# Softmax of an attention step: maximum subtracted and sums taken on VectorE, one exponential over four blocks on ScalarE

## The edit

The maximum is no longer negated and handed to the exponential as its bias. VectorE subtracts it from all four blocks with one instruction of 580 columns, ScalarE takes one exponential of 580 columns with neither bias nor accumulator, and VectorE sums the four blocks with a second reduction before the reciprocal. Two semaphores are added.

```diff
             def exps(n):
-                st = stat[:, n % 2]
                 act.wait_ge(nm_ready, n + 1)
-                for k in range(4):
-                    p = s_all[:, n % 2, k, 0:KEYS]
-                    last = nc.scalar.activation(p, p, ACT.Exp, bias=st[:, 0, k:k + 1], accum_out=st[:, 1, k:k + 1])
-                last.then_inc(es_ready, 1)
+                p = s_all[:, n % 2, :, :]
+                nc.scalar.activation(p, p, ACT.Exp).then_inc(es_ready, 1)
...
                 dve.wait_ge(s_evac, n + 1)
-                v.tensor_reduce(st[:, 0, 0:4], s_all[:, n % 2, :, 0:KEYS], AX_X, ALU.max, negate=True).then_inc(nm_ready, 1)
+                v.tensor_reduce(st[:, 0, 0:4], s_all[:, n % 2, :, 0:KEYS], AX_X, ALU.max).then_inc(max_ready, 1)
+                dve.wait_ge(max_ready, n + 1)
+                v.tensor_tensor(s_all[:, n % 2, :, :], s_all[:, n % 2, :, :], st[:, 0, 0:4].unsqueeze(2).to_broadcast([P, 4, KEYS]), ALU.subtract).then_inc(nm_ready, 1)

             def normed(n):
                 st = stat[:, n % 2]
                 dve.wait_ge(es_ready, n + 1)
+                v.tensor_reduce(st[:, 1, 0:4], s_all[:, n % 2, :, 0:KEYS], AX_X, ALU.add).then_inc(den_ready, 1)
+                dve.wait_ge(den_ready, n + 1)
                 v.reciprocal(st[:, 2, 0:4], st[:, 1, 0:4]).then_inc(rd_ready, 1)
```

More of the change, by code:

```diff
@@ L211, in trunk_program @@
         hn_sq, hn_sum, qn_step = sem("hn_sq"), sem("hn_sum"), sem("qn_step")
-        s_full, s_evac, nm_ready, es_ready, rd_ready, pn_ready = sem("s_full"), sem("s_evac"), sem("nm_ready"), sem("es_ready"), sem("rd_ready"), sem("pn_ready")
+        s_full, s_evac, nm_ready, es_ready, rd_ready, pn_ready, max_ready, den_ready = sem("s_full"), sem("s_evac"), sem("nm_ready"), sem("es_ready"), sem("rd_ready"), sem("pn_ready"), sem("max_ready"), sem("den_ready")
         pt_full, pw_evac, pm_evac, o_full = sem("pt_full"), sem("pw_evac"), sem("pm_evac"), sem("o_full")
```

## The program it belongs to

```python
def softmax_with_sink(logits, sink):
    sink_col = jnp.broadcast_to(sink, logits.shape[:-1] + (1,))
    probs = jax.nn.softmax(jnp.concatenate([logits, sink_col], axis=-1), axis=-1)
    return probs[..., :-1]
...
    s_band = jnp.einsum('bnqhgd,bnshd->bhgnqs', qr, kb)
    s_band = s_band - slopes[:, :, None, None, None] * dist
    s_band = jnp.where(valid, s_band, NEG_INF)
    s_meta = jnp.einsum('bnqhgd,bmhd->bhgnqm', qr, km)
    probs = softmax_with_sink(jnp.concatenate([s_meta, s_band], axis=-1), sink[None, :, :, None, None, None])
    o_real = (jnp.einsum('bhgnqm,bmhd->bnqhgd', probs[..., :N_META], vm)
              + jnp.einsum('bhgnqs,bnshd->bnqhgd', probs[..., N_META:], vb))
```

## Where the time went without the edit

| | before |
|---|---|
| median of 3 runs (lowest to highest) | 2009.18 us (2006.87 to 2009.38) |
| profiled execution, its own time | 2009.5 us |
| profiled execution, span | 2007.7 us |
| TensorE (PE) busy | 1970.2 us, 98% |
| VectorE (DVE) busy | 978.9 us, 49% |
| ScalarE (ACT) busy | 609.8 us, 30% |
| granted TensorE clock, mean | 0.978 |

### Profiler output for the unedited kernel

The page is one execution under the profiler, slowest core; times in us unless marked ns, Lnnn a source line. Parts: engine busy times, 40 slices in busy tenths (PEclk is TensorE's granted clock), DMA queues, the critical chain, the costliest instruction groups (busy, mean ns, idle before and its releaser), DMA issues.

```text
span 2007.7 us, 34488 instructions
## 1 busy us (share of the span) xinstructions
PE 1970.2 (98%) x14135; PEld 1847.7 (92%) x14135; DVE 978.9 (49%) x1099; ACT 609.8 (30%) x715; POOL 334.7 (17%) x517
## 2 busy tenths in 40 slices
PE   7999999999989999999999999999999999999999
PEld 7999999899979999999999999999777778888887
DVE  5444367764556444344554433445565554443443
ACT  5222222342223222222342222224354332222222
POOL 2888889501021000000000000000000000000000
PEclk9999999999989999999999999999987699999999
DMA  6332444444323332332243333322310033324323
GB/s 171 84 94 79 132 157 132 154 111 141 123 69 84 84 84 79 110 84 81 74 118 84 85 89 100 84 80 88 104 43 22 22 105 84 94 85 114 84 74 94
DMA packets 328443, 189.70 MB, mean 94 GB/s; under 512 B 7224, under 2 KB 322904, under 8 KB 327864
## 3 DMA queue, kind: packets, MB, share of 16 engines
q1 hardware_dynamic: 323280, 166.81, 29.8%
q0 software_dynamic: 4768, 21.89, 3.4%
q10 hardware_dynamic: 328, 0.07, 0.0%
HBM read 175.66 MB, written 11.89 MB: 93 GB/s over the span
## 4 chain that ended last, share of the span: by engine, by line
PE 93%; DVE 3%; ACT 2%; issue 1%; ACTq 0%; DVEq 0%
PE ps L655 85%; PE ps L940 2%; PE ps L904 1%; PE ps L976 1%; PE ps L998 1%; DVE wl L1285 1%; ACT arena L1238 1%; PE ps L1000 1%; PE ps L950 1%; PE ps L696 0%; PE ps L794 0%; DVE arena L1616 0%; PE ps L795 0%; PE ps L796 0%; PE ps L987 0%
## 5 line engine op out<-in xcount | busy, mean ns | idle before, releaser
L655 PE MATMUL ps<-xh,wh 128*128 128x264 f32 (+1 forms) x2704 | 619.5, 300 | 0.3 <-DVE t_a L1338 0.2
L655 PE MATMUL ps<-xl,wh 128*128 128x264 f32 (+1 forms) x2704 | 619.1, 300 | 0.0
L655 PE MATMUL ps<-xh,wl 128*128 128x264 f32 (+1 forms) x2704 | 617.8, 299 | 0.0
L1285 DVE TENSOR_TENSOR wl<-raw,wh 128x2048 fp32r<-128x2048 f32 x174 | 419.6, 2411 | 162.8 <-ACT wh L1036 162.8
L655 PEld LDWEIGHTS ps<-xh,wh 128*128 128x128 f32 x2704 | 432.1, 188 | 17.6 <-issue 0.7
L655 PEld LDWEIGHTS ps<-xl,wh 128*128 128x128 f32 x2704 | 430.9, 188 | 15.6 <-issue 0.2
L655 PEld LDWEIGHTS ps<-xh,wl 128*128 128x128 f32 x2704 | 430.6, 188 | 15.0
L1036 ACT ACTIVATE wh<-raw 128x2048 fp32r<-128x2048 f32 x174 | 331.5, 1905 | 222.4 <-PE ps L655 211.3
L655 PE MATMUL ps<-act_h,wh 128*128 128x264 f32 (+1 forms) x1456 | 344.8, 305 | 7.8 <-DVE wl L1285 4.9
L655 PE MATMUL ps<-act_l,wh 128*128 128x264 f32 (+1 forms) x1456 | 344.3, 304 | 0.0
L655 PE MATMUL ps<-act_h,wl 128*128 128x264 f32 (+1 forms) x1456 | 343.5, 304 | 0.0
(11 more groups left out here) (257 smaller groups left out, 1207.9 us busy)
## 6 DMA issues: line engine op xcount, KB each, us to landing
raw<-in_ff_w_gate SPq DMA_DIRECT2D x88, 512.0 KB, 4.0
raw<-in_ff_w_up SPq DMA_DIRECT2D x88, 512.0 KB, 5.2
raw<-in_ff_w_down SPq DMA_DIRECT2D x64, 384.0 KB, 3.7
raw<-in_ff_w_down SPq DMA_DIRECT2D x64, 320.0 KB, 3.4
arena<-ssm_tables POOLq DMA_DIRECT2D x4, 2392.0 KB, 9.3
raw<-in_even_w_in SPq DMA_DIRECT2D x16, 512.0 KB, 4.8
raw<-in_attn_w_qkv SPq DMA_DIRECT2D x12, 512.0 KB, 4.2
ssm_tables<-arena POOLq DMA_DIRECT2D x8, 512.0 KB, 3.0
```

Source lines behind the costliest of these rows:

```text
L655: last = nc.tensor.matmul(ps[:, 2 * pair + hf, 0:nh], w[:, slot, b * P:(b + 1) * P], x[:, k0 + k, c0 + hf * nh:c0 + (hf + 1) * nh], start= ...
L1285: v.tensor_tensor(wl[:, c % 2, :], raw[:, c % 2, :], wh[:, c % 2, :].bitcast(F32), ALU.subtract).then_inc(wl_ready, 1)
```

## A guess before measuring

The prediction took the kernel as bound by TensorE, the change acting only in 16 attention turns. Seven loop-paced turns added 3.9 us and some seven TensorE-paced turns about 1 us, together about 5 us: 2014 us, range 2008 to 2021 us.

## Measured

The edit hardly moved the run time (+0.42%).

The kernel after takes 2015.95 us (median of 6 runs, 2014.36 to 2017.21) against 2006.76 us (median of 6 runs, 2006.21 to 2009.38). The ratio is 1.0042, with a 95% interval of 1.003 to 1.0054: slower by 0.42%, which is 6 to 11 us. The profiled execution took 2017.21 us, with a span of 2015.4 us, 7.7 us more than before.

What follows compares the result with a forecast made beforehand.

Steps and rivals of the forecast that it cites:

- The main cause: Attention turns paced by the VectorE and ScalarE loop: VectorE gains 1.6 us, ScalarE gives back 1.05 us a turn.
- The estimates scaled from 512 to 580 columns: Attention turns: from 589 ns and 692 ns at 512 columns, about 0.65 us for the exponential, 0.78 us for the subtraction.
- The growth of a turn: Attention turns where the VectorE and ScalarE loop sets the pace: each grows by about 0.55 us.
- The step that missed: Attention: the loop paces seven of 16 turns, 3.9 us in all; in most of the second half the chain stays on TensorE.
- at most 0.2 us more a turn: Some seven turns paced by TensorE at its lower clock, about 5.8 us each: the loop's 6.0 us adds about 1 us.
- the clock may fall at other places: TensorE's granted clock: its falls may move, by some microseconds either way; query turns cost more at the lower clock.
- The rival of the prediction: Attention: TensorE hides VectorE's 1.6 us, high output starts 1 us earlier in seven turns; about 2002 us; faster: chance 0.11.

## Looking back

### Why the prediction was right, and where a step missed

**The direction and its cause.** Forecast were 2014 us (2008 to 2021) and slower; measured are 2015.95 us against 2006.76 us before, a ratio of 1.0042 (1.003 to 1.0054). The main cause is the one forecast. The starts of the 16 low outputs, the last thing that VectorE writes for a step, cut the attention into 15 turns; the first half, turns 1 to 8, also holds query work. In these turns VectorE and ScalarE work in one serial loop (low output, copy, division, scaling, maximum, exponential, high output), and the change puts 1.60 us more on VectorE and takes only 1.02 us from ScalarE (1.71 - 0.69). The chain after runs through that loop, and one late turn of it takes 6.08 us where it took 5.51 us. The runs show both halves: with the one exponential alone the kernel took 2001.2 us against 2007.66 us before, with VectorE's subtraction and sum and four exponentials without bias 2024.7 us, and with the change less its subtraction 2005.42 us, a ratio to before of 0.9981 to 1.0. So without the subtraction the change is about level with before, and the subtraction makes the loss.

**What was luck in the number.** The forecast added 5 us to 2009.18 us, the median of the three runs known by then; over six runs the kernel before takes 2006.76 us. The measured growth is 9.2 us by the medians and 6.52 us in the profiled attention. That 2014 us came within 2 us of 2015.95 us owes 2.4 us to the higher start.

**The sizes of the terms.** The estimates scaled from 512 to 580 columns held: 0.65 us forecast (in strict proportion 589 ns give 0.67 us) and 0.69 us measured for the exponential, 0.78 and 0.77 us for the subtraction, 0.76 and 0.75 us for the sum. The growth of a turn was forecast as 0.55 us and was 0.54 to 0.58 us in turns 3, 7 and 9 to 11, where the loop paced the turn both before and after; turns 1 and 2 grew by 1.15 us together, and so did 5 and 6. For an exponential without a pointer operand the Trainium skill, page "ScalarE: Activation LUTs", section "What ACT_TABLE_LOAD costs", gives 186 ns and 0.833 ns a column. By it an estimate for 580 columns is 0.67 us, and the trace has 0.687 us.

**The step that missed: how many turns the loop paces.** The prediction counted seven turns at 0.55 us, and held the second half to be TensorE's, with at most 0.2 us more a turn, since the chain of waits stayed on TensorE there. But before the change the outputs of turns 9 to 11 came every 5.51 to 5.54 us, which is the loop's pace, while TensorE needed 5.81 us a turn at the low clock. TensorE had a lead from the turns before and used it up: its last score products of a turn ended 4.93, 4.63, 4.33 and 4.07 us ahead of the low outputs at 1549.52, 1555.03, 1560.54 and 1566.08 us, and scaling, maximum, exponentials and high output behind them take 4.05 us. Only from turn 12 on does VectorE's scaling wait for TensorE, 0.21 us, and the turns last 5.81 us. The chain names TensorE for this stretch since its work has no gap there up to 1573.65 us, though until turn 12 the loop set when each output was written. After the change all five turns last 6.08 or 6.09 us. They grew by 0.57, 0.58, 0.54, 0.27 and 0.28 us, 2.24 us in all where at most 1 us was forecast for the second half.

**Terms that the sum lacked.** The stretch from the first scaling to the first low output grew by 1.08 us, and turn 8, which holds a norm of the queries, by 0.84 us. Against that, turn 4 shrank by 1.10 us: its twelve query products took 5.42 us in the chain before and 4.12 us after, at mean granted clocks of 0.51 (1512.19 to 1517.61 us) and 0.70 (1516.23 to 1520.35 us) of the full 2.4 GHz. In both kernels the clock rose from the lower of its two levels, 1.2 GHz, at about 1518 us, and after the change these products began 4 us later, so about half of them ran at the full clock. So the clock gave back 1.30 us; what set the moment of its rise no run shows. The prediction had said that the clock may fall at other places, and put no term to it. The other turns of the first half (1 to 3 and 5 to 7) gave 3.46 us. The sum of 3.46 - 1.10 + 0.84 + 2.24 + 1.08 is the attention's 6.52 us. The last two turns didn't change.

**The rival of the prediction: a faster end at 2002 us,** if TensorE hid VectorE's added work and the shorter exponential let the high output start earlier. The high output starts later in all, since the subtraction stands ahead of it, and TensorE hides next to nothing of VectorE's part: with subtraction and sum on VectorE and four exponentials without bias a late turn takes 6.73 us and the kernel is 17.0 us slower. That the exponential alone gains is right, but only 6.5 us (5.28 us in the profiled attention), not the 16 x 1.02 = 16 us that it takes off ScalarE, as TensorE's own 5.81 us (late turns) and about 6.1 us (turns with query products) lie closely under the loop. Gains stop at this floor. A loss is only made smaller by it, where TensorE was the one that paced before: 0.27 us in place of 0.57 us in turn 12.

**The clock.** In 1540 to 1600 us the mean granted clock fell from 0.60 to 0.54, and TensorE's busy time from 58.22 to 52.78 us. That the clock fell here is no slowing of the turns: the attention ends at 1593.87 us in place of 1586.35 us, so less full-clock work lies in the window. In the late turns 9 to 13 alone the clock is 0.50, which is 1.2 GHz, in both kernels. There TensorE is busy for 28.07 of 28.18 us before and for 28.50 of 30.42 us after, so it idles 1.9 us where it idled 0.1 us. In the kernel without the subtraction it is busy for all of the 28.27 us of these turns, at 0.50 too. So TensorE's idle time came with the longer loop, and not with the clock.

**What stays open.** The attention explains 6.52 us of the profiled 7.7 us. The other 1.0 us is there before the attention starts. Over the traces of all six kernels, the four partial ones included, the first scaling starts between 1465.34 and 1468.08 us, with no relation to the edits (the slowest kernel starts earliest), so I take it for scatter between executions; no run isolates it. The timed difference of 6 to 11 us holds the 6.52 us near its lower end. Why turn 8 grew by 0.84 us, and not by 0.57 us, no run isolates.

### What to carry to other kernels

In a serial loop over two engines compare what one gains with what the other loses, not the count of instructions: here seven fewer instructions a turn on ScalarE bought 1.02 us for 1.60 us of VectorE. Read the pace of a loop from the interval between its outputs and compare it with the work of the engine that the chain names; a chain that stays on a full queue can hide a loop that sets the rate, and an engine that lies closely under the loop bounds a gain, but not a loss. Before taking an accumulator off an instruction, look at the distance from start to start and not at the length of its read: here four reads of 186 ns each cost 0.38 us, and the reduction in their place 0.76 us. With the sum alone moved to VectorE the kernel took 2012.67 us against 2007.66 us.

### What the hardware showed that was not expected

- A bias held in memory makes an exponential of 145 columns 405 ns long, and without it the same takes 312 ns. The Trainium skill, page "ScalarE: Activation LUTs", section "What ACT_TABLE_LOAD costs", says that each such operand adds about 93 ns and that activations back to back overlap by about 93 ns; these traces agree: 405 - 312 = 93 ns, and without accumulators exponentials of 405 ns with bias start 0.31 us apart, so they overlap by 0.09 us.
- The read of an accumulator is a row of its own, 186 ns, but costs about half of that. From one exponential of 145 columns to the next the distance from start to start is 0.40 us with bias and accumulator, 0.31 us with the bias alone ((1.33 - 0.40) / 3), and 0.30 to 0.33 us with the accumulator alone. So either of the two, dropped first, gives back about 0.09 us for each exponential. What the second gives back when it is dropped too is not shown, as no run has four exponentials with neither.
